# Key tiles between value chunks, the forget gate by exp and ln on ScalarE, sample keys in a key bank

### Which function is being tuned?

```python
z = rmsnorm(x, norm_mix_g) @ w_in        # gq gk gv gg ga hq hf hi hg mix_a mix_b
gla_log_a = log_sigmoid(ga @ gla_w_a_up + gla_b_a) / 16
f = lb + (1.0 - lb) * sigmoid(hf)        # forget gate of HGRN2
h_k, h_log_f = 1.0 - f, log(f)
# chunked gated linear attention, per head:
b = cumsum(log_a); b_last = b[-1]
scores = where(causal, (q * exp(b)) @ (k * exp(-b)).T, 0)
o = scores @ v + (q * exp(b)) @ S
S = exp(b_last) * S + (k * exp(b_last - b)).T @ v
# head norm and gates:
o = rmsnorm(o, g_norm) * silu(gate); o_mix = sigmoid(mix_a) * o_gla + sigmoid(mix_b) * o_hgrn
# memory:
hm = rmsnorm(mem, norm_mem_g); mem_k, mem_v = hm @ w_mem_k, hm @ w_mem_v
```

### What does the change do?

Three things change. (1) In the order of chunks, the key tiles of group g + 1 no longer all stand ahead of the value chunks of group g: one or two come first, the rest one by one between the four value chunks, and the remaining blocks of `w_in` are spread anew, up to three of them ahead of each of the last memory key tiles. A group's mixed tokens begin ahead of those key tiles, and the GLA decay logits get a place of their own. (2) The forget gate of HGRN2: before, exp on ScalarE, then add, reciprocal and scale on VectorE, then 1 - f and ln for the four tiles of a group together on ScalarE. After, per tile, relu(x + 30), exp, ln(1 + e), exp(-ln) on ScalarE give a first sigmoid, VectorE makes one Newton step of two operations, ScalarE takes ln(f) and the key from it with per-partition scales, and the scan over the tokens runs per tile. (3) The sample keys of a group are turned into bank KB[1] instead of VB[0], so `scores` no longer waits for the sums or the outputs of the group before; the memory tokens' squares are summed in KB[1] instead of SUM, with tiles of their own for the root.

```diff
--- before.py
+++ after.py
@@ -183,38 +183,54 @@
     some(1)
+    mark("logits", 3)
     for g in range(2, NG):
-        if g + 1 < NG:
-            for t in range(group_tiles(g + 1)[1]):
-                keys(g + 1, t)
-                if t == 0 and g > 2:
-                    mark("sums", g - 1)
-                if t == (1 if is_gla(g + 1) else 0):
-                    mark("mixed", g)
-                some(t % 2 if g > 3 else 0)
-        else:
-            some(8)
-            for t in range(4):
-                mem_key(t)
-                if t == 0:
-                    mark("sums", g - 1)
-            mark("mixed", g)
-        some(1) if g + 1 < NG else mem_key(4)
-        for q in range(KT // QK):
-            mixer_value(g, q)
-            if q + 1 < KT // QK:
-                some(1)
-        if g + 1 < NG:
-            some(1)
+        last = g + 1 == NG
+        tiles = 5 if last else group_tiles(g + 1)[1]
+        tile_of = iter(range(tiles))
+        def next_tile():
+            t = next(tile_of, None)
+            if t is not None:
+                mem_key(t) if last else keys(g + 1, t)
+        if last:
+            some(2)
+        mark("mixed", g)
+        if g > 2:
+            mark("sums", g - 1)
+        next_tile()
+        if tiles == HPG:
+            next_tile()
+        some(1)
+        mixer_value(g, 0)
+        next_tile()
+        mixer_value(g, 1)
+        next_tile()
+        some(1)
+        mixer_value(g, 2)
+        next_tile()
+        some(1)
+        mixer_value(g, 3)
+        next_tile()
+        if not last:
+            some(2 if g > 3 else 1)
             mark("outputs", g)
...
             some(1)
+            if g + 2 < NG and is_gla(g + 2):
+                mark("logits", g + 2)
+            some(1)
+    some(1)
     mark("outputs", NG - 1)
...
     for t in range(6, KT):
+        some(min(3, len(BLOCKS) * (KT // QK) - sum(st["kind"] == "m" for st in s)))
         mem_key(t)
@@ -318,9 +334,15 @@
             if is_gla(g):
-                pe[i].append(("decay_logits", (g, t)))
+                at = MARKS.get(("logits", g), i)
+                pe[at].append(("decay_logits", (g, t)))
+                act[at].append(("logits", (g, t)))
+                dve[at].append(("logits", (g, t)))
             act[i].append(("key_tile", (g, t)))
-            dve[i].append(("key_tile", (g, t)))
+            if not is_gla(g):
+                dve[i].append(("key_tile", (g, t)))
+                act[i + 1].append(("forget", (g, t)))
+                dve[i + 1].append(("scan", (g, t)))
     for g in range(NG):
@@ -349,27 +371,29 @@
         i = TILE_AT[first_tile(g + 1) - 1]
-        act[i + 1].append(("log_decay", g))
-        dve[i + 2].append(("decays", g))
-        act[i + 3].append(("exps", g))
-        dve[i + 4].append(("decayed", g))
+        if is_gla(g):
+            act[i + 1].append(("log_decay", g))
+            i += 1
+        dve[i + 1].append(("decays", g))
+        act[i + 2].append(("exps", g))
+        dve[i + 3].append(("decayed", g))
     for n, (what, _, _) in enumerate(BLOCKS):
...
     for k in range(4):
-        act[e - 3 + k].append(("mem_high", k))
-        act[e + k // 2].append(("mem_squares", k))
-        pe[e + 1 + k // 2].append(("mem_sum", k))
-        dve[e + 1 + (k + 1) // 2].append(("mem_low", k))
+        act[e - 1 + k].append(("mem_high", k))
+        act[e + 1 + k // 2].append(("mem_squares", k))
+        pe[e + 2 + k // 2].append(("mem_sum", k))
+        dve[e + 2 + (k + 1) // 2].append(("mem_low", k))
     dve[e + 4].append(("mem_mean", 0))
...
     dve[e + 5].append(("mem_scale", 0))
-    pe[e + 8].append(("mem_roots", 0))
-    dve[e + 8].append(("mem_roots", 0))
+    pe[e + 6].append(("mem_roots", 0))
+    dve[e + 6].append(("mem_roots", 0))
     for t in range(KT):
         dve[TILE_AT[24 + t]].append(("mem_key", t))
-    e = MARKS["sums", NG - 1]
+    e = BLOCK_END[BWO - 1] + 1
     act[e + 2].append(("mix_root", 0))
@@ -423,6 +447,11 @@
+def forget_number(g, t):
+    return HPG * sum(not is_gla(k) for k in range(g)) + t + 1
 def mix_number(g, e):
@@ -485,6 +514,7 @@
         q_pr, q_in = qq[:, :, 0:NPR], qq[:, :, NPR:NPR + T]
+        guess_m, half_m = (r3(n, (3 * QK + k) * M * 4, [P, M]) for k, n in enumerate(("guess_m", "half_m")))
         sqm = [r3(f"sqm{b}", b * QK * M * 4, [P, QK, M]) for b in range(4)]
@@ -532,6 +562,8 @@
         oml = sb("oml", [P, KT])
+        minus_oml = sb("minus_oml", [P, KT])
+        bound = sb("bound", [P, 1])
         small = sb("small", [P, 64])
@@ -567,6 +599,7 @@
         MERGE, KB, VB, SUM = PB[2], PB[3:5], PB[5:8], PB[7]
+        MEM_SUM = KB[1]
         X_OUT = [PB[0], PB[1], PB[2], PB[7]]
@@ -746,8 +779,11 @@
                     pe.wait_ge(S("scores_kept"), st["group"])
+                    pe.wait_ge(S("keys_kept"), st["group"])
                 if n == 24:
                     pe.wait_ge(S("mem_low"), 4)
+                if n == 25:
+                    pe.wait_ge(S("rows_rooted"), 2)
                 dst = KB[n % 2][:, 0:c]
@@ -800,8 +836,6 @@
                     pe.wait_ge(S("logits_used"), min(GH, sum(is_gla(k) for k in range(min(g + 2, NG)))) * GK // P)
-                    if g == NG - 1:
-                        pe.wait_ge(S("rows_rooted"), 2)
                     if mix_number(g, e) == 0:
@@ -890,12 +924,8 @@
                     pe.wait_ge(S("value_kept"), g + 1)
-                elif g == len(STATE_GROUPS):
-                    pe.wait_ge(S("sums_kept"), g)
-                else:
-                    pe.wait_ge(S("outputs_kept"), g)
                 for t in range(nt):
-                    mm = pe.matmul(VB[0][0:2 * L, t * P:(t + 1) * P], ke2[:, t, :], ident[:], start=True, stop=True)
+                    mm = pe.matmul(KB[1][0:2 * L, t * P:(t + 1) * P], ke2[:, t, :], ident[:], start=True, stop=True)
                     if g in STATE_GROUPS:
@@ -954,8 +984,6 @@
                 pe.wait_ge(S("squared"), g + 1)
-                if g >= len(STATE_GROUPS):
-                    pe.wait_ge(S("keys_kept"), min(g + 2, NG))
                 if is_gla(g):
@@ -1008,9 +1036,10 @@
                         if arg == 0:
-                            pe.wait_ge(S("sstate_kept"), NG - 1)
+                            pe.wait_ge(S("key_kept"), 24)
+                            pe.wait_ge(S("keys_kept"), NG)
                         for k in range(QK):
-                            mm = pe.matmul(SUM[:, 0:M], ones[:], sqm[arg][:, k, :], start=(arg == 0 and k == 0), stop=(arg == 3 and k == QK - 1))
+                            mm = pe.matmul(MEM_SUM[:, 0:M], ones[:], sqm[arg][:, k, :], start=(arg == 0 and k == 0), stop=(arg == 3 and k == QK - 1))
                         mm.then_inc(S("mem_summed"), 1)
@@ -1021,7 +1050,7 @@
                         pe.wait_ge(S("mem_rooted"), 1)
-                        token_roots(rsm, VB[1])
+                        token_roots(rsm, MEM_SUM)
                     elif what == "mixed_tokens":
@@ -1136,24 +1165,37 @@
                     copy(kS[:, t, :], KB[n % 2][:, 0:NA]).then_inc(S("key_kept"), 1)
-                    act.wait_ge(S("logits_done"), t0 + t + 1)
-                    act.activation(ex[:, t, :], VB[1 + t][:, 0:NA], ACT.Abs, bias=col("ba", t0 + t)).then_inc(S("abs_ready"), 1)
                 else:
-                    act.activation(ex[:, t, :], KB[n % 2][:, 0:NA], ACT.Exp, scale=-1.0).then_inc(S("key_kept"), 1)
+                    act.activation(ex[:, t, :], KB[n % 2][:, 0:NA], ACT.Relu, bias=bound[:]).then_inc(S("key_kept"), 1)
+                    act.wait_ge(S("key_kept"), n + 1)
+                    own(act.activation(ex[:, t, :], ex[:, t, :], ACT.Exp, scale=-1.0, bias=bound[:]))
+                    settle()
+                    own(act.activation(kS[:, t, :], ex[:, t, :], ACT.Ln, bias=ones[:, 0:1]))
+                    settle()
+                    act.activation(kS[:, t, :], kS[:, t, :], ACT.Exp, scale=-1.0).then_inc(S("forget_guessed"), 1)
+            def forget(g, t):
+                h = group_tiles(g)[0] - 8 + t
+                act.wait_ge(S("forget_ready"), forget_number(g, t))
+                act.activation(ex[:, t, :], kS[:, t, :], ACT.Ln, scale=minus_oml[:, h:h + 1], bias=lb[:, h:h + 1]).then_inc(S("forget_logged"), 1)
+                own(act.activation(kS[:, t, :], kS[:, t, :], ACT.Identity, scale=oml[:, h:h + 1], bias=oml[:, h:h + 1]))
+            def logits(g, t):
+                t0, nt = group_tiles(g)
+                if t == 0 and g:
+                    act.wait_ge(S("scores_done"), g)
+                act.wait_ge(S("logits_done"), t0 + t + 1)
+                act.activation(ex[:, t, :], VB[1 + t][:, 0:NA], ACT.Abs, bias=col("ba", t0 + t)).then_inc(S("abs_ready"), 1)
...
                 t0, nt = group_tiles(g)
-                if is_gla(g):
-                    act.wait_ge(S("abs_ready"), t0 + nt)
-                    own(act.activation(ex[:, 0:nt], ex[:, 0:nt], ACT.Exp, scale=-1.0))
-                    settle()
```

(66 more changed lines are left out.)

### Where does the old version spend its time?

How to read it: one execution, slowest core, us unless ns; L and a number is a source line. 1 busy time by engine, 2 the same in 40 slices (tenths; PEclk the granted TensorE clock), 3 DMA queues, 4 the chain that set the end, 5 groups by cost and what they waited for, 6 DMA issues and landing times.

```text
span 1438.8 us, 16892 instructions; the slowest of 8 cores (1418.7 to 1438.8 us)
## 1 busy us (share of the span) xinstructions
PE 1281.1 (89%) x6864; PEld 941.6 (65%) x6864; DVE 1042.8 (72%) x1112; ACT 789.7 (55%) x798; POOL 20.5 (1%) x39
## 2 busy tenths in 40 slices
PE   4999999889998999899999999889688888887776
PEld 1666868667695979778899777657444454454433
DVE  6465895775878698877666766545678888887777
ACT  3344554564656474675633655544556656565655
POOL 0000000000000000000000000100000000000000
PEclk9999999888998999899999999988889999998999
DMA  9956775776968576876745986996999999999994
GB/s 284 321 190 220 244 240 203 256 252 206 297 209 286 177 283 229 274 257 245 264 148 186 348 290 242 292 303 233 320 327 341 344 337 345 341 325 340 346 341 198
DMA packets 56996, 391.42 MB, mean 272 GB/s; under 512 B 6940, under 2 KB 7936, under 8 KB 12048
## 3 DMA queue, kind: packets, MB, share of 16 engines
q1 hardware_dynamic: 53192, 373.90, 75.7%
q0 software_dynamic: 3728, 16.45, 3.6%
HBM read 385.46 MB, written 4.87 MB: 271 GB/s over the span
## 4 chain that ended last, share of the span: by engine, by line
PE 56%; DVE 18%; DMA 16%; ACT 7%; issue 3%; DVEq 0%; SPq 0%; ACTq 0%
DMA raw<-in_w_rest 13%; DVE wL L1382 11%; PE B L738 6%; PE B L735 6%; PE B L755 6%; PE B L756 5%; PE B L759 5%; ACT wH L1075 4%; PE B L783 3%; PE B L784 3%; PE B L793 3%; DMA raw<-in_w_heads 3%; PE B L872 2%; PE B L812 2%; PE B L726 2%
## 5 line engine op out<-in xcount | busy, mean ns | idle before, releaser
L1382 DVE TENSOR_TENSOR wL<-raw,wH 128x2048 fp32r<-128x2048 f32 (+1 forms) x336 | 757.6, 2277 | 224.8 <-ACT wH L1075 223.9
L1075 ACT ACTIVATE wH<-raw 128x2048 fp32r<-128x2048 f32 (+1 forms) x336 | 632.3, 1899 | 211.1 <-DMA raw<-in_w_rest 78.5
L738 PE MATMUL B<-wL,XA 128*84 128x512 f32 (+1 forms) x692 | 201.4, 415 | 20.0 <-DVE wL L1382 19.3
L735 PE MATMUL B<-wH,XA 128*84 128x512 f32 (+1 forms) x692 | 202.2, 416 | 19.0 <-ACT wH L1075 13.9
L738 PEld LDWEIGHTS B<-wL,XA 128*84 128x84 f32 x692 | 108.2, 161 | 89.9 <-DVE wL L1382 37.5
L735 PEld LDWEIGHTS B<-wH,XA 128*84 128x84 f32 x692 | 103.5, 160 | 73.1 <-ACT wH L1075 19.0
L755 PE MATMUL B<-hH,wH 128*128 128x264 f32 x384 | 99.0, 294 | 0.0
L756 PE MATMUL B<-hL,wH 128*128 128x264 f32 x384 | 97.7, 291 | 0.0
L872 PEld LDWEIGHTS B<-stack,Z 84*128 84x128 f32 x428 | 61.0, 211 | 38.7 <-ACT Z L1075 20.2
L872 PE MATMUL B<-stack,Z 84*128 84x42 f32 x428 | 60.6, 296 | 24.4 <-ACT Z L1075 14.0
L726 PE MATMUL B<-raw,hN 128*42 128x512 f32 (+1 forms) x152 | 71.4, 620 | 9.7 <-DMA raw<-in_w_heads 9.7
(11 more groups left out here) (270 smaller groups left out, 1638.7 us busy)
## 6 DMA issues: line engine op xcount, KB each, us to landing
raw<-in_w_rest SPq DMA_DIRECT2D x187, 1024.0 KB, 17.8
raw<-in_w_heads SPq DMA_DIRECT2D x160, 1024.0 KB, 7.1
raw<-in_w_rest SPq DMA_DIRECT2D x8, 768.0 KB, 20.9
xa<-in_xa SPq DMA_DIRECT2D x1, 2112.0 KB, 11.7
gtok<-in_xtok POOLq DMA_DIRECT2D x1, 2048.0 KB, 15.3
s0g<-in_s_gla POOLq DMA_DIRECT2D x4, 512.0 KB, 7.1
out_gla_s<-s0g POOLq DMA_DIRECT2D x4, 512.0 KB, 2.9
mem<-in_mem POOLq DMA_DIRECT2D x1, 2048.0 KB, 16.5
```

The lines of the kernel that those rows point to most:

```text
L735: pe.matmul(dst, X[:, q * QK + k, :], wh[:, k, :], start=(q == 0 and k == 0), stop=False)
L738: mm = pe.matmul(dst, X[:, q * QK + k, :], wl[:, k, :], start=False, stop=(st["last"] and k == QK - 1))
L1075: return act.activation(dst, src, ACT.Copy, scale=scale)
L1382: return dve.tensor_tensor(dst, x, y, op)
```

### What were the times without the change?

| | us |
|---|---|
| runs of the kernel before | 1449.87, 1508.89, 1512.41 (median 1508.89) |
| profiled execution, span of the slowest core | 1438.8 |
| spans of the 8 cores in it | 1418.7 to 1438.8 |
| PE / PEld busy | 1281.1 (89%) / 941.6 (65%) |
| DVE busy | 1042.8 (72%) |
| ACT busy | 789.7 (55%) |
| chain that ended last, by engine | PE 56%, DVE 18%, DMA 16%, ACT 7%, issue 3% |
| data moved | 391.42 MB, mean 272 GB/s |

### Faster or slower?

Run time went down by 0.92%.

The changed kernel took 1434.9 us (median of 14 runs, 1431.73 to 1526.59), the kernel before 1449.83 us (14 runs, beside it). The longest runs of both are disturbed ones and stay out of the ratio, 0.9908, with a 95% interval of 0.9891 to 0.9925: faster by 0.9%, some 13 us. The profiled execution took 1439.36 us and has a span of 1437.4 us on its slowest core. The profile of before, with 1438.8 us, came from an execution shorter than the usual timed one, so the two spans can't be subtracted; stages and waits are compared instead.

What follows compares the result with a forecast made beforehand. TensorE, not quite fully busy, was taken to bound the kernel where the change acts. Gains of 12 + 3 + 4 + 3 + 4 = 26 us, less 2 for ScalarE, gave 24 us off 1449.87: 1426 us, range 1400 to 1484.

Steps and rivals of the forecast that it cites:

- VectorE and ScalarE have more TensorE work under which to make AX; 12 of the 16.3 us back: At the mixed tokens, the reorder was to win back 12 of 16.3 us that TensorE waits for AX's low part.
- Some 27 us less on VectorE, I count 3 us: At the forget gate, dropping the reciprocal was to save VectorE some 27 us over 16 tiles, counted as 3 us gained.
- Sample keys in a key bank take away a wait of the scores, 4 us: At the scores, the new bank was to remove their wait for the outputs, 4 us by estimate.
- Blocks between the memory key tiles fill the pauses at the end of the mixer, 3 us: At the mixer's end, blocks placed between memory key tiles were to fill TensorE's pauses, 3 us.
- A tenth of the 40 us of lost clock, 4 us: From 250 to 650 us, fewer pauses were assumed to let TensorE's clock hold, 4 us of 40 us.
- ScalarE's small operations take 2 us back: At the forget gate, three more small operations a tile on ScalarE, at about 60% load, were to cost 2 us.
- the way to the other side, 2 us a tile exposed: ScalarE's serial gate chain ahead of the weight splits might expose 32 us over 16 tiles, making the time about 1458.

### Why the gain was 13 us and not 24, and which part gave it

The main cause of the measured outcome, 0.9908 or some 13 us, is the new forget gate together with the new order of chunks. With the old gate put back into the changed kernel it took 0.9997 of the time before, so the order by itself gives nothing; with the old order put back, 0.9956, so the gate by itself gives about half; with only the new PSUM banks, 0.9998. In the profiles the mixer, the stage up to the first matmul of `w_out`, got 11.6 us shorter a core: 5.4 us of TensorE's idle time and 6.3 us of its matmuls' busy time, 5.1 of which are full-clock time that the clock's records show as lost before and not after (a record's length times one minus the granted share).

- **VectorE and ScalarE have more TensorE work under which to make AX; 12 of the 16.3 us back.** The wait went as forecast, in place and size: TensorE's idle time ahead of the mixed tokens, the product that makes AX, fell from 17.5 to 4.8 us a core, and it was the order that did it (4.3 us with the old gate, 15.5 with the new gate in the old order). The old order had the next group's decays fall due on VectorE between this group's value chunks, ahead of AX. That the removed wait becomes time was the step that failed. With the order and the old gate the waits for AX went and the time stayed, because the same work met TensorE elsewhere: 7.5 us at the first memory key tile, 3.5 more at the values on AX, 2.4 at the outputs, 1.9 at the memory squares, over a kernel with only the new banks; all gaps 34.1 us in both. The matmuls of the mixed tokens also ran 7.3 us shorter, at a higher clock, and those of the outputs and sample states 7.8 us longer.
- **Some 27 us less on VectorE, I count 3 us.** VectorE's busy time in the mixer fell by 25 us a core (529.5 to 504.8). But the term was mis-sized: the gate is worth 0.4% (6 us) in the old order and 0.9% (13 us) in the new. It was priced through VectorE's time alone, and that is only a part of it. With a reciprocal of 1.80 us a tile put back on VectorE, its result unused, the kernel took 0.9927 (0.9897 to 0.9958), still clear of the 0.9997 (0.9983 to 1.0012) of the old gate. In the profiles VectorE's time is worth 5.4 us of the mixer, nearly all in TensorE's gaps (34.0 us with the reciprocal, 29.0 without), and the rest of the gate 5.1 us, all in the matmuls' busy time and most of it in the clock. What could bring this rest is the form of the chain, which is argued and not shown: a scan per tile as it comes, the group's decays one chunk earlier, and no 1 - f and ln over four tiles (1.18 and 1.08 us) at the group's end on ScalarE. Which of these counts wasn't tried. The Trainium skill, "VectorE: DVE Perf Modes", section "First, the fixed hardware budget", says that Reciprocal is an iterative divide with a repeat count of 8, not a Newton step. The trace shows what it takes here: 1803 ns beside 434 ns for a two-operation pass over the same 128 x 264 elements.
- **Sample keys in a key bank take away a wait of the scores, 4 us.** The banks alone took 0.9998; the wait ahead of the sample keys' turn was there, but only 1.1 us a core, and it fell to 0.2. No row stood behind the 4 us.
- **Blocks between the memory key tiles fill the pauses at the end of the mixer, 3 us.** The other way: the first memory key tile now comes nine chunks earlier and the low parts of the memory tokens only three, and TensorE waits 7.9 us a core for them; VectorE makes them in four passes of 1.7 us between splits of 2.28 us. Moving the tile two chunks back put a wait of 10.0 us for the memory roots in its place (0.99), and moving the roots too left 5.7 us (0.9873, 0.9823 to 0.9924). So moving one stage only handed the wait to the next of the same chain on VectorE; its cost in time is not resolved.
- **A tenth of the 40 us of lost clock, 4 us.** About right. The full-clock time lost in the mixer went from 45.0 to 42.5 us a core, and while a matmul ran, where it costs time, from 44.0 to 38.9: 5.1 us, in single profiles. But it is not the sum of the pauses that sets it: the order with the old gate had the same gaps as the banks alone (34.1 us) and lost more (46.9 us in the mixer against 41.4). In the kernel with the new gate in the old order the clock is nearly all there is: 92.0 us lost a core in the whole kernel against 99.4 before, for a mean span 6.3 us shorter.
- **ScalarE's small operations take 2 us back, and the way to the other side, 2 us a tile exposed.** ScalarE got 29 us a core busier in the mixer (396.5 to 425.1), 3.1 us a tile instead of 1.0, which "three small operations more" undercounted. The 32 us that the chain might have exposed did not appear, and the busy time cost nothing that shows: with the new gate in the old order the kernel became faster. Both chains need exp and ln on ScalarE; the Trainium skill, "ScalarE: Activation LUTs", section "Table sets: the hidden batching unit", names one set that has both, so that going from one to the other needs no new load. The trace agrees: one table load in the whole profile of before, and one in that of after.
- **The sum.** 1426 us was forecast, 24 us below; 1434.9 us was measured, and the direction was right. That it lies in the range of 1400 to 1484 says little, as that range also holds no change at all. That the sum came out within twice the gain is partly luck: 12 us were put on the order, which alone gives nothing, 7 on banks and pauses, which gave nothing or the other way, and 3 on the gate, without which there is no gain. The 24 were added from waits that were taken as if each were on its own. All the terms lie in the mixer, which got 11.6 us shorter a core. The later stages have the same code; in the two profiles they took 651.6 us before and 659.9 after, while the timed gain is not smaller than the mixer's. In every profile with the new order they are longer (656.1 to 659.9 us, five kernels) than in any with the old one (651.6 to 654.8, three kernels). Whether the order gives part of the mixer's gain back there stays open.

### What carries over to other kernels?

Before a wait is counted as a gain, ask what that engine does next and whether the engine that it waited for is behind in general; here 13 us of waits went and came back at other places, until the late engine's chain was made shorter as well. Do not price a chain only by the busy time it takes away; put that time back alone (an operation whose result is unused) to see what else the change gives. Add up TensorE's idle time and its matmuls' busy time apart: here half of the gain was in the second, at a higher granted clock, and no list of waits shows it. When work is moved earlier in the order, check that what it needs moves as far.

### What did the runs show of the hardware?

Reciprocal on VectorE took 1803 ns for 128 x 264 fp32 elements, 4.2 times as long as a two-operation scalar_tensor_tensor pass (434 ns). On ScalarE an exp or ln of the same size took 515 ns from SBUF, 424 ns without a bias, and 592 ns with a scale and a bias for each partition. In the clock's records TensorE's clock stands at full speed or at half of it. In the changed kernel (core 1) it stood at half from 629.7 to 636.5 us, after TensorE had begun to wait for the memory tokens' low parts at 624.3; the wait ended at 633.0, and the 128 x 256 matmuls behind it took 0.41 us until 636.3 and 0.28 us from 636.5 on. The sum of the gaps does not tell the loss: the new order with the old gate had as many gap microseconds in the mixer as the banks alone (34.1 and 34.1) and lost 46.9 us of full-clock time there against 41.4; in the whole kernel, over the runs of each that the ratios are made from, 101.2 against 98.2 us a core.
